# The first feed-forward in three parts instead of two, with eight landing places for weights, products of ones ahead of the first weights, and another order of the first loads

## The chip, the cores and the metric

The kernel runs on the 8 cores of one Trainium2 chip. All run the same program and none waits for another; the chip has two dies of four cores each. The metric is the device time of the slowest core, in microseconds (us), as a median of several runs. The profile shows one execution, and its page the slowest core of it, here core 1.

Per core: TensorE (PE) multiplies matrices from SBUF into PSUM, VectorE (DVE), ScalarE (ACT) and GpSimd (POOL) work element by element, and SyncE (SP) issues nearly all transfers (DMAs) from HBM. Each engine runs its own instructions in order, and semaphores tie the engines together.

## The reference, cut to what matters

One encoder layer over 512 tokens of 1024 features, with a feed-forward at each end. What this case is about is the first one and the projection behind it:

```python
h = h + 0.5 * swiglu(rmsnorm(h, g_ffn1[l]), w1_gate[l], w1_up[l], w1_down[l])   # 1024 -> 2816 -> 1024

n = rmsnorm(h, g_mix[l])
p = n @ w_in[l]
q, k, v, f, gate_f, gate_a = jnp.split(p, split_at, axis=-1)
y_f = fourier_mixer(f) @ w_fourier_branch[l]
y_a = gqa_axial_attention(q, k, v, q_gain[l], k_gain[l], tables) @ w_attn_branch[l]
merged = jax.nn.sigmoid(gate_f) * y_f + jax.nn.sigmoid(gate_a) * y_a
h = h + merged @ w_out[l]
h = h + memory_cross_attention(...)
h = h + 0.5 * swiglu(rmsnorm(h, g_ffn2[l]), w2_gate[l], w2_up[l], w2_down[l])
```

`swiglu(x)` is `(silu(x @ w_gate) * (x @ w_up)) @ w_down`. Inputs and weights are float32.

## The kernel before, in words

Every core computes the first feed-forward and the keys and values for all 512 tokens; from the queries on it works on its own 64 tokens alone. All weights come from one array, `stream`, cut into 105 chunks of up to 128 x 2048 numbers (1 MB), in the order in which they are used. `CHUNKS` and `FIRST` name them: two chunks (gate, up) for each of the 11 pairs of hidden tiles (`gate_up1_0` to `gate_up1_10`), eight chunks for each half of the down projection (`down1_0_0` to `down1_1_3`, two chunks each), then `k`, `q0`, `q1`, `v`, `gf0`, `gf1`, `f0`, `f1` and so on to `down2_1`.

**Landing places.** SP issues the chunks in order (`load`, L406). The function `places` hands each chunk the place that has been free for longest, so a chunk waits until the chunk that lay in its place was used (`BEFORE`, semaphore `chunk_used`). Six places (`RING`) are there from the start; others (`SLOT_FREE`) are parts of SBUF that serve something else at first, and join the list at a named chunk once their former user is done: three of them at `gf0`, the others later. SP is one queue: behind a chunk that waits, all later ones wait too.

**Split weights.** For the first feed-forward, `k` and `v`, each number is split into a high and a low part. ACT copies a chunk to its high part in one of four buffers (`hi_through`, L494), DVE subtracts (`lo_through`, L799) and leaves the low part where the chunk landed, and PE makes three products for each pair of tiles: high by high, high by low, low by high (`product`, L358 to L360, 128 x 512 each).

**Start.** The first two chunks (gate and up of pair 0) and x come in quarters: 256 KB of gate weights, two x tiles (512 KB), 256 KB of up weights, and so on. ACT makes the high parts (`high` for x, which also needs the gains from its own queue), DVE the low ones (`low`), and PE works through k tile by k tile (`first_pair_by_k`). Then ACT squares x and DVE adds the squares up, and between the fourth and the fifth square both make the parts of chunk 2 (`if d == 3`).

**The two halves.** Each half has its gate and up products, pair by pair, with DVE, ACT and DVE finishing a pair (`gate_t`, `silu_t`, `up_t`, `ff_hi`, `ff_lo`), and then four down steps p, each for two tiles of h, which DVE adds to h from PSUM (`h<-ps_c`, `h<-ps_d`, L914). In the second half DVE and ACT also make the parts of the new h for the next stage (`x_parts`) and its squares.

**Behind it.** PE multiplies `k` (`project_new`), turns two tiles of h (`turn_features(0)` and `(1)`, L1333), multiplies `q0`, turns the row factors (`turn_factors`, L1340), multiplies the second chunk of `q0`, then `q1`, `v`, and later the rest. `q0` and what follows it, except `v`, is multiplied from the landed chunk itself, own tokens against 256 columns of weights (`piece`, L1298). Turned tiles of h go through PSUM to `h_turned`, which lies in F + 32 to F + 48 KiB of SBUF. The tables of the rotary embedding (`rope_cos`, `rope_sin`) are loaded over ACT's queue at the start of the second half. The last 13 chunks are the second feed-forward's down weights; the last unit, `down2_1`, has seven (4, 4, 4, 4, 2, 2, 2 tiles, 14 k tiles in the last five). After its last product some small steps on DVE, ACT and PE end the kernel with the store of the result.

## Time and profile before

| | |
|---|---|
| median of 3 runs | 577.79 us (576.76 to 578.07) |
| the profiled execution | 576.98 us |
| span of its slowest core (core 1) | 575.2 us |
| spans of all cores | 570.8 to 575.2 us |
| PE busy | 555.3 us (97%) |
| ACT, DVE, POOL busy | 172.4, 230.1, 19.5 us |
| DMA | 105.80 MB, mean 184 GB/s |
| mean granted clock, core by core | 0.995 to 0.999 |

The span is the time from a core's first instruction to its last; the device time of the same execution is 1.8 us longer than the longest span. A share of busy time says little here by itself: a PE instruction counts as busy from its start to its modelled end, and these overlap. A product of 128 x 512 on split weights starts 0.227 us after the one ahead of it and is booked with 0.39 us.

### The profile page before, as it was taken

To read this page: it belongs to the slowest core of one execution; us is meant where nothing else is said; L and a number is where in the kernel's file an instruction comes from. 1 tells how busy PE (TensorE), PEld (TensorE's weight loads), DVE (VectorE), ACT (ScalarE), POOL (GpSimd) and SP (SyncE) were. 2 spreads that over 40 slices of the span, in tenths; PEclk is the share of its full clock that TensorE was granted. 3 is DMA by queue.
4 is the path that set the end of the run, shared out by engine and by line. 5 is a ranking of instruction groups with operands and counts; after the bars stand their busy time and mean duration, and the time that the engine had idled before them with its cause. 6 is when DMAs were issued, how large, how long until landed. Compare 5 with 4: busy or idle time off the path is not lost.

```text
span 575.2 us, 7137 instructions; the slowest of 8 cores (570.8 to 575.2 us)
## 1 busy us (share of the span) xinstructions
PE 555.3 (97%) x3073; PEld 432.8 (75%) x3073; DVE 230.1 (40%) x279; ACT 172.4 (30%) x222; POOL 19.5 (3%) x29
## 2 busy tenths in 40 slices
PE   4999999999999999999999999999999999899976
PEld 3878888888888888888888888877875667656643
DVE  4576543542432322542641555567732132311101
ACT  4554311311322111321311333344753601400100
POOL 0000000000000000000000000100007110000000
PEclk9999999999999999999999999999999999999997
DMA  8972321211233242421211243499999999999993
GB/s 206 290 268 89 132 74 60 105 55 59 106 129 134 95 173 74 145 75 46 92 46 47 91 129 152 172 317 335 339 304 325 250 329 335 337 340 335 312 318 139
DMA packets 18175, 105.80 MB, mean 184 GB/s; under 512 B 2272, under 2 KB 2784, under 8 KB 7904
## 3 DMA queue, kind: packets, MB, share of 16 engines
q1 hardware_dynamic: 17424, 104.41, 55.2%
q10 hardware_dynamic: 720, 0.94, 0.5%
q8 instruction: 24, 0.39, 0.3%
q14 instruction: 7, 0.06, 0.0%
HBM read 105.08 MB, written 0.26 MB: 183 GB/s over the span
## 4 chain that ended last, share of the span: by engine, by line
PE 87%; DMA 9%; DVE 1%; SPq 1%; ACT 1%; issue 0%; DVEq 0%; ACTq 0%
PE ps_b L1298 13%; PE ps_a L359 7%; PE ps_a L358 7%; PE ps_a L360 7%; DMA raw<-stream 6%; PE ps_b L359 6%; PE ps_b L358 6%; PE ps_b L360 6%; PE ps_c L358 4%; PE ps_c L359 4%; PE ps_d L359 4%; PE ps_c L360 4%; PE ps_d L360 4%; PE ps_d L358 4%; DMA h<-xT 3%; PE ps_a L1420 1%
## 5 line engine op out<-in xcount | busy, mean ns | idle before, releaser
L494 ACT ACTIVATE w_hi<-raw 128x2048 fp32r<-128x2048 f32 (+3 forms) x46 | 68.5, 1497 | 65.9 <-PE ps_d L360 33.5
L799 DVE TENSOR_TENSOR w_lo<-raw,w_hi 128x2048 fp32r<-128x2048 f32 (+3 forms) x46 | 81.2, 1774 | 15.6 <-ACT w_hi L494 15.6
L358 PE MATMUL ps_a<-x_parts,w_hi 128*128 128x512 f32 x176 | 69.5, 395 | 7.9 <-DVE x_parts L816 7.9
L360 PE MATMUL ps_a<-x_parts,w_lo 128*128 128x512 f32 x176 | 69.0, 392 | 0.0
L359 PE MATMUL ps_a<-x_parts,w_hi 128*128 128x512 f32 x176 | 69.0, 392 | 0.0
L358 PE MATMUL ps_b<-x_parts,w_hi 128*128 128x512 f32 x160 | 62.7, 392 | 0.0
L359 PE MATMUL ps_b<-x_parts,w_hi 128*128 128x512 f32 x160 | 62.7, 392 | 0.0
L360 PE MATMUL ps_b<-x_parts,w_lo 128*128 128x512 f32 x160 | 62.6, 391 | 0.0
L1298 PE MATMUL ps_b<-raw,scaled 128*64 128x256 f32 (+1 forms) x448 | 49.9, 375 | 0.0
L358 PEld LDWEIGHTS ps_a<-x_parts,w_hi 128*128 128x128 f32 x176 | 33.4, 190 | 15.1 <-issue 8.1
L1298 PEld LDWEIGHTS ps_b<-raw,scaled 128*64 128x64 f32 x448 | 30.6, 137 | 15.1 <-issue 2.1
L799 DVE TENSOR_TENSOR up_t<-ps_b,row_factor 128x1024 f32<-128x1024 f32 x10 | 12.2, 1223 | 68.4 <-PE ps_b L360 68.4
L494 ACT ACTIVATE ff_hi<-up_t 128x1024 fp32r<-128x1024 f32 x11 | 11.7, 1063 | 91.8 <-DVE up_t L799 91.8
L359 PEld LDWEIGHTS ps_a<-x_parts,w_hi 128*128 128x128 f32 x176 | 33.3, 189 | 7.1 <-issue 0.2
L360 PEld LDWEIGHTS ps_a<-x_parts,w_lo 128*128 128x128 f32 x176 | 33.3, 189 | 7.0
L358 PEld LDWEIGHTS ps_b<-x_parts,w_hi 128*128 128x128 f32 x160 | 30.3, 189 | 6.4
L360 PEld LDWEIGHTS ps_b<-x_parts,w_lo 128*128 128x128 f32 x160 | 30.3, 189 | 6.3
L359 PEld LDWEIGHTS ps_b<-x_parts,w_hi 128*128 128x128 f32 x160 | 30.3, 189 | 6.3
L358 PE MATMUL ps_c<-ff_hi,w_hi 128*128 128x512 f32 x88 | 34.2, 389 | 0.0
L359 PE MATMUL ps_c<-ff_lo,w_hi 128*128 128x512 f32 x88 | 34.2, 389 | 0.0
L360 PE MATMUL ps_c<-ff_hi,w_lo 128*128 128x512 f32 x88 | 34.2, 389 | 0.0
L358 PE MATMUL ps_d<-ff_hi,w_hi 128*128 128x512 f32 x88 | 34.2, 389 | 0.0
(229 smaller groups left out, 751.1 us busy)
## 6 DMA issues: line engine op xcount, KB each, us to landing
raw<-stream SPq DMA_DIRECT2D x79, 1024.0 KB, 13.1
raw<-stream SPq DMA_DIRECT2D x8, 768.0 KB, 4.2
raw<-stream SPq DMA_DIRECT2D x8, 640.0 KB, 3.8
raw<-stream SPq DMA_DIRECT2D x8, 512.0 KB, 22.5
raw<-stream SPq DMA_DIRECT2D x8, 256.0 KB, 9.1
h<-xT SPq DMA_DIRECT2D x4, 512.0 KB, 9.8
mem<-memT SPq DMA_DIRECT2D x1, 1024.0 KB, 13.0
dft<-position_dft SPq DMA_DIRECT2D x1, 256.0 KB, 18.9
```

What stands on the lines that cost most here:

```text
L358: nc.tensor.matmul(out, a[0], b[0], start=start, stop=False)
L359: nc.tensor.matmul(out, a[0], b[1], start=False, stop=False)
L360: return nc.tensor.matmul(out, a[1], b[0], start=False, stop=stop)
L494: return nc.scalar.activation(out, in_, ACT.Copy, scale=scale)
L799: return nc.vector.tensor_tensor(out, a, b, op)
L1298: last = nc.tensor.matmul(unit_bank(u)[rows, :], stack[:, k, :], raw[SLOT[c]][:, first:first + cols], start=k == 0, stop=k == k_tiles - 1)
L1420: last = nc.tensor.matmul(zt_bank[:, d * P:(d + 1) * P], h_turned[:, 4 * half + d, k, :], dft[:, k, :], start=k == 0, stop=k == TOKEN_TILE ...
```

## The change

- **Three parts.** The first feed-forward goes in three parts of 4, 4 and 3 pairs (`PARTS`) instead of two halves of 6 and 5. The down weights of a part are one chunk for each step p (8 tiles, in the last part 6) instead of two, so there are 12 such chunks instead of 16, 101 chunks in all instead of 105. h is added to three times instead of twice. In the first down step of a part only the last two hidden tiles (`LATE`) wait for the last pair.
- **Landing places.** The hidden values of a part take 32 KiB instead of 48, and the 16 KiB that are left over (F + 32 to F + 48) are two more landing places: `RING` is 8. They are the places where `h_turned` lies later, so a chunk from `k` on that lies there is the last one in them (`TURNED_PLACES`), and the turns of h tiles 0 and 1 move behind the fourth k tile of `v`. `gf0` goes to the ring instead of to the first of the further places, which join at `gf1`. `q_hi` and `k_both` move too, and the place at 8 KiB (`raw_kib`) is now free after the last turn of h.
- **Rotary tables.** Their region holds hidden values in every part now, so their two loads move from ACT's queue at the start of the second half to the same queue behind the first feed-forward and the high part of `v`.
- **Start.** PE makes 14 products of `ones` by `ones` (128 x 128, into a PSUM bank that nothing reads) ahead of its first real one. x's first tile is loaded first and alone, then the gate quarter, the up quarter, and then x's second tile; ACT and DVE take tile 0 of x ahead of the weights.

The core of the diff:

```diff
+WARM_UP = 14
+
+
+PARTS = (range(0, 4), range(4, 8), range(8, FF_PAIRS))
+PART_TILES = tuple(2 * len(pairs) for pairs in PARTS)
+LAST = len(PARTS) - 1
+LATE = 2
 DOWN_PAIRS = D_TILES // 2
...
+for _h in range(len(PARTS)):
+    for _j in PARTS[_h]:
         _chunks(f"gate_up1_{_j}", (D_TILES, COLS), (D_TILES, COLS))
     for _p in range(DOWN_PAIRS):
-        _chunks(f"down1_{_h}_{_p}", (HALF_SPLIT[_h], COLS), (HALF_SPLIT[_h], COLS))
+        _chunks(f"down1_{_h}_{_p}", (PART_TILES[_h], COLS))
...
-RING = 6
+RING = 8
+TURNED_PLACES = 6, 7
...
-        free.append((b, c))
+        if not (c >= FIRST["k"] and b in TURNED_PLACES):
+            free.append((b, c))
...
-SLOT, BEFORE = places(RING, {FIRST["gf0"]: 3, FIRST["gf0"] + 3: 1, FIRST["yf0"] - 1: 3, FIRST["ya0"] + 1: 1, FIRST["ya1"]: 1,
+SLOT, BEFORE = places(RING, {FIRST["gf1"]: 3, FIRST["f1"]: 1, FIRST["yf0"]: 3, FIRST["ya0"] + 1: 1, FIRST["ya1"]: 1,
                              FIRST["ck0"]: 1, FIRST["cv"]: 2, FIRST["ffn2_1"]: 2, FIRST["ffn2_8"] + 1: 1})
...
-        ff_hi = at("ff_hi", [P, 12, TOKENS], F, F32R)
-        ff_lo = at("ff_lo", [P, 12, TOKENS], F + 24, F32R)
+        ff = at("ff", [P, max(PART_TILES), 2, TOKENS], F, F32R)
...
-        k_both = at("k_both", [P, 2, 2, TOKENS], 4, F32R)
-        q_hi = at("q_hi", [P, D_TILES, 2, OWN], 0, F32R)
+        k_both = at("k_both", [P, 2, 2, TOKENS], 0, F32R)
+        q_hi = at("q_hi", [P, D_TILES, 2, OWN], F + 12, F32R)
...
-        raw_kib = [*(16 + 8 * b for b in range(RING)), F + 24, hi_kib[2], hi_kib[3], hi_kib[0], X, X + 8, X + 16,
-                   hi_kib[1], F + 8, F + 32, 0, 8, F, F + 16, F + 40]
+        raw_kib = [*(16 + 8 * b for b in range(6)), F + 32, F + 40, F + 24, hi_kib[2], hi_kib[3], hi_kib[0], X, X + 8,
+                   X + 16, hi_kib[1], 8, F + 32, 0, F + 8, F, F + 16, F + 40]
...
         SLOT_FREE = dict(zip(range(RING, len(raw)), (
-            ("chunk_used", FIRST["k"]), ("chunk_used", HI_LAST[2] + 1), ("chunk_used", HI_LAST[3] + 1),
-            ("chunk_used", FIRST["k"] + 1), ("v_features", 1),
-            ("v_features", 2), ("v_features", 3), V_USED, ("q_lo", 2), ("zt_full", 2),
-            ("scores", N_HEADS // 2), ("scores", N_HEADS // 2), ("pv", N_KV), ("pv", N_KV),
-            ("chunk_used", FIRST["cv"] + 1))))
-
-        MEM_WITH = SLOT.index(15)
+            ("chunk_used", FIRST[f"gate_up1_{PARTS[LAST][0]}"]), ("chunk_used", HI_LAST[2] + 1),
+            ("chunk_used", HI_LAST[3] + 1), ("chunk_used", FIRST["k"] + 1), ("v_features", 1), ("v_features", 2),
+            ("v_features", 3), V_USED, ("h_turned", D_TILES), ("zt_full", 2), ("scores", N_HEADS // 2),
+            ("scores", N_HEADS // 2), ("pv", N_KV), ("pv", N_KV), ("chunk_used", FIRST["cv"] + 1))))
+
+        MEM_WITH = SLOT.index(17)
...
                 s = slice(QUARTER * p, QUARTER * (p + 1))
+                if p == 0:
+                    sp.dma_start(h[:, 0, :], xT[:, 0, :]).then_inc(x_loaded[0], 16)
                 sp.dma_start(raw[0][:, s], stream[0, :, s]).then_inc(first_loaded[p], 16)
-                sp.dma_start(h[:, 2 * p:2 * p + 2, :], xT[:, 2 * p:2 * p + 2, :]).then_inc(x_loaded[p], 16)
+                if p > 0:
+                    sp.dma_start(h[:, 2 * p:2 * p + 2, :], xT[:, 2 * p:2 * p + 2, :]).then_inc(x_loaded[p + 1], 16)
                 sp.dma_start(raw[1][:, s], stream[1, :, s]).then_inc(second_loaded[p], 16)
+                if p == 0:
+                    sp.dma_start(h[:, 1, :], xT[:, 1, :]).then_inc(x_loaded[1], 16)
...
+                if d == 0:
+                    high(0, G_FFN1, (x_loaded[0], 16))
...
-                high(d, G_FFN1, (x_loaded[d // 2], 16))
+                if d > 0:
+                    high(d, G_FFN1, (x_loaded[d if d < 2 else d // 2 + 1], 16))
...
-            for half in range(2):
-                if half == 1:
-                    act.wait_ge(S["chunk_used"], FIRST[f"gate_up1_{HALF_PAIRS[1][0]}"])
-                    act.dma_start(rope_cos[:, :], rope[0]).then_inc(S["rope_loaded"], 16)
-                    act.dma_start(rope_sin[:, :], rope[1]).then_inc(S["rope_loaded"], 16)
-                for j in HALF_PAIRS[half]:
+            for part, pairs in enumerate(PARTS):
+                for j in pairs:
                     c = FIRST[f"gate_up1_{j}"]
...
+                    two = slice(2 * (j - pairs[0]), 2 * (j - pairs[0]) + 2)
+                    copy(ff[:, two, 0, :], up_t[:, :, :]).then_inc(S["ff_hi"], 1)
                 for p in range(DOWN_PAIRS):
-                    hi_through(FIRST[f"down1_{half}_{p}"] + 3)
-                    if half == 1:
+                    hi_through(FIRST[f"down1_{part}_{p}"] + 2)
+                    if part == LAST:
                         if p == DOWN_PAIRS - 1:
...
+            act.wait_ge(S["chunk_used"], FIRST["k"])
+            act.dma_start(rope_cos[:, :], rope[0]).then_inc(S["rope_loaded"], 16)
+            act.dma_start(rope_sin[:, :], rope[1]).then_inc(S["rope_loaded"], 16)
...
-            act.wait_ge(S["h_turned"], 2)
+            turned_high(0)
+            turned_high(1)
...
+                if d == 0:
+                    low(0, 0, G_FFN1)
...
+                if d > 0:
+                    low(d, 0, G_FFN1)
...
+                    if j != pairs[-1]:
+                        lo_through(c + 3)
...
-                    c = FIRST[f"down1_{half}_{p}"]
-                    lo_through(c + 2)
+                    c = FIRST[f"down1_{part}_{p}"]
+                    lo_through(c + 1)
                     for m in range(2):
                         d = 2 * p + m
                         if m == 0:
-                            dve.wait_ge(S["down_tile"], DOWN_PAIRS * half + p + 1)
+                            dve.wait_ge(S["down_tile"], DOWN_PAIRS * part + p + 1)
                         else:
-                            dve.wait_ge(S["chunk_used"], c + 2)
-                        if half == 1:
...
+                        if part > 0:
+                            dve.wait_ge(S["h_new"], D_TILES * (part - 1) + d + 1)
...
+            pe.wait_ge(S["consts_set"], 1)
+            for _ in range(WARM_UP):
+                nc.tensor.matmul(ps_d[:, 0, 0:P], ones[:, :], ones[:, :], start=True, stop=True)
...
+                def down(p, k_ranges):
+                    c, out = FIRST[f"down1_{part}_{p}"], (ps_c, ps_d)[p % 2]
+                    for pairs_ready, k_range in k_ranges:
+                        pe.wait_ge(S["ff_lo"], pairs_ready)
+                        for m in range(2):
+                            for k in k_range:
+                                last = product(out[:, m, :], weight(c, k, m), (ff[:, k, 0, :], ff[:, k, 1, :]),
+                                               k == 0, k == tiles - 1)
+                            if m == 0 and k == tiles - 1:
+                                last.then_inc(S["down_tile"], 1)
+                    last.then_inc(S["chunk_used"], 1)
...
+                        pe.wait_ge(S["h_new"], D_TILES * part + 2 * p - 2)
+                    pe.wait_ge(*lo_ready(FIRST[f"down1_{part}_{p}"]))
+                    if p == 0:
+                        down(p, [(pairs[-1], range(tiles - LATE)), (pairs[-1] + 1, range(tiles - LATE, tiles))])
+                    else:
+                        down(p, [(pairs[-1] + 1, range(tiles))])
...
             pe.wait_ge(S["consts_loaded"], 32)
-            pe.wait_ge(S["h_new"], 2 * D_TILES)
-            turn_features(0)
+            pe.wait_ge(S["h_new"], len(PARTS) * D_TILES)
             pe.wait_ge(S["up_out"], FF_PAIRS)
-            turn_features(1)
...
             head_stat(1)
+            pe.wait_ge(S["taken"], 2)
+            turn_features(0)
+            pe.wait_ge(S["unit_out"], 2)
+            turn_features(1)
```

Where PE stands behind `k`. The first row of each piece is the last product of `k` (`ps_a`), L1298 (L1317 after) is a `q0` or `q1` piece, L1333 turns a tile of h, L1340 (L1359 after) turns the row factors. Before:

```order
L360 MATMUL ps_a<-x_parts,w_lo_159 128x512
L1333 MATMUL ps_d<-ident,h 128x128 [waits h_new,consts_loaded]
L1333 MATMUL ps_d<-ident,h 128x128 x3
L1333 MATMUL ps_b<-ident,h 128x128 [waits up_out]
L1333 MATMUL ps_b<-ident,h 128x128 x3
L1298 MATMUL ps_b<-raw_139,x_own 64x256 [waits x_own_made,raw_loaded3]
L1298 MATMUL ps_b<-raw_139,x_own 64x256 x7
L1340 MATMUL ps_c<-ident,row_factor 128x128 [waits n_factor]
L1340 MATMUL ps_c<-ident,row_factor 128x128 x3
L1298 MATMUL ps_b<-raw_140,x_own 64x256 [waits raw_loaded4]
L1298 MATMUL ps_b<-raw_140,x_own 64x256 x7
L1298 MATMUL ps_b<-raw_141,x_own 64x256 [waits h_turned_act,own_factor_out,raw_loaded5,token_factor_out,n_neg_half]
```

After:

```order
L363 MATMUL ps_a<-x_parts,w_lo_160 128x512
L1317 MATMUL ps_b<-raw_138,x_own 64x256 [waits raw_loaded3,up_out,x_own_made,h_new,consts_loaded]
L1317 MATMUL ps_b<-raw_138,x_own 64x256 x7
L1359 MATMUL ps_c<-ident,row_factor 128x128 [waits n_factor]
L1359 MATMUL ps_c<-ident,row_factor 128x128 x3
L1317 MATMUL ps_b<-raw_139,x_own 64x256 [waits raw_loaded4]
L1317 MATMUL ps_b<-raw_139,x_own 64x256 x7
L1317 MATMUL ps_b<-raw_140,x_own 64x256 [waits own_factor_out,raw_loaded5,token_factor_out,n_neg_half]
```

The four rows with `ident,h` are gone from between `k` and `q0`, so that `q0`, the turn of the row factors and `q1` stand directly behind `k`; the wait of `q1` for `own_factor_out` and `token_factor_out` is still there.

What SP issues from `k` on. Before, raw_136 to raw_141 are the six places of the ring and raw_142 and up the further ones; the rows are `k`, `q0` (2), `q1` (2), `v`, `gf0` (2), `gf1` (2), `f0`:

```order
L406 DMA raw_138<-stream 128x2048 [waits chunk_used]
L406 DMA raw_139<-stream 128x2048 [waits chunk_used]
L406 DMA raw_140<-stream 128x2048 [waits chunk_used]
L406 DMA raw_141<-stream 128x2048 [waits chunk_used]
L406 DMA raw_136<-stream 128x2048 [waits chunk_used]
L406 DMA raw_137<-stream 128x2048 [waits chunk_used]
L406 DMA raw_142<-stream 128x2048 [waits chunk_used]
L406 DMA raw_143<-stream 128x2048 [waits chunk_used]
L406 DMA raw_144<-stream 128x2048 [waits chunk_used]
L406 DMA raw_145<-stream 128x2048 [waits chunk_used]
L406 DMA raw_138<-stream 128x2048 [waits chunk_used]
```

After, raw_135 to raw_142 are the eight places of the ring and raw_143 and up the further ones; the rows are the same chunks:

```order
L409 DMA raw_137<-stream 128x2048 [waits chunk_used]
L409 DMA raw_138<-stream 128x2048 [waits chunk_used]
L409 DMA raw_139<-stream 128x2048 [waits chunk_used]
L409 DMA raw_140<-stream 128x2048 [waits chunk_used]
L409 DMA raw_141<-stream 128x2048 [waits chunk_used]
L409 DMA raw_142<-stream 128x2048 [waits chunk_used]
L409 DMA raw_135<-stream 128x2048 [waits chunk_used]
L409 DMA raw_136<-stream 128x2048 [waits chunk_used]
L409 DMA raw_143<-stream 128x2048 [waits chunk_used]
L409 DMA raw_144<-stream 128x2048 [waits chunk_used]
L409 DMA raw_145<-stream 128x2048 [waits chunk_used]
```

`q1`'s second chunk and `v` now land in the two new places, and `gf0` in the places of the down chunks of p = 2 and p = 3 of the last part. Before, `v` waits for the last chunk of the first feed-forward and `gf0` until all of it was used; after, it is the second chunk of `gf0` that waits for its last chunk.

## Rows read from the trace of the kernel before

**Rows 1.** page, part 2: busy share of DMA, 40 slices of 14.4 us.
```profile
DMA  8972321211233242421211243499999999999993
```

**Rows 2.** waits of PE: what for, us in total, times, longest.
```profile
PE ps_b L1298 <- DMA raw<-stream: 4.8, 3, 2.1
```

**Rows 3.** timeline of PE, end: start, us, instruction, count, idle before, releaser.
```profile
544.81 7.99 PE L1298 MATMUL ps_b<-raw,ff_own 128*64 128x256 f32 x72
553.71 1.95 PE L1298 MATMUL ps_b<-raw,ff_own 128*64 128x256 f32 x16 [0.90 <-DMA raw<-stream]
557.53 1.95 PE L1298 MATMUL ps_b<-raw,ff_own 128*64 128x256 f32 x16 [1.87 <-DMA raw<-stream]
561.54 7.96 PE L1298 MATMUL ps_b<-raw,ff_own 128*64 128x256 f32 x56 [2.07 <-DMA raw<-stream]
```

**Rows 4.** two stretches: busy us (count) by engine, PEclk, DMA share, GB/s.
```profile
380.00:540.00 160.00, 157.89 (x1247) 110.83 (x1247) 59.66 (x119) 53.96 (x108) 16.15 (x19) 1.00 1.00 322
560.00:570.00 10.00, 8.28 (x58) 4.76 (x58) 0.42 (x1) 0.00 (x0) 0.00 (x0) 0.83 0.53 200
```

**Rows 5.** line L406, issues of 370.8 to 372.5 us, time to landing.
```profile
L406 SPq DMA_DIRECT2D raw<-stream x3: 328/427/811, 370.9 to 372.1; - x3
...
DMA to landing us min/median/max: 4.8/7.3/10.2
```

**Rows 6.** line L406, issues of 385.2 to 500 us.
```profile
L406 SPq DMA_DIRECT2D raw<-stream x42: 327/328/1836, 385.4 to 497.7; - x42
...
DMA to landing us min/median/max: 9.7/16.0/31.2
```

**Rows 7.** line L406, the last issue.
```profile
L406 SPq DMA_DIRECT2D raw<-stream x1: 2592/2592/2592, 537.6 to 537.6; - x1
...
DMA to landing us min/median/max: 30.2/30.2/30.2
```

**Rows 8.** DMA issues: count, KB each, median us to landing.
```profile
rope_cos<-rope ACTq DMA_DIRECT2D x1, 256.0 KB, 5.7
...
final_gain_sb<-final_gain ACTq DMA_DIRECT2D x1, 256.0 KB, 10.3
```

**Rows 9.** timeline of PE: first products, first of chunk 2 (`ps_c`).
```profile
7.92 0.76 PE L358 MATMUL ps_a<-x_parts,w_hi 128*128 128x512 f32 x1 [7.92 <-DVE x_parts L816]
...
13.11 0.40 PE L358 MATMUL ps_a<-x_parts,w_hi 128*128 128x512 f32 x1
...
31.95 0.39 PE L360 MATMUL ps_b<-x_parts,w_lo 128*128 128x512 f32 x1
32.39 0.50 PE L358 MATMUL ps_c<-x_parts,w_hi 128*128 128x512 f32 x1
```

**Rows 10.** timeline of DVE, low part of chunk 2.
```profile
30.04 2.29 DVE L799 TENSOR_TENSOR w_lo<-raw,w_hi 128x2048 fp32r<-128x2048 f32 x1 [0.97 <-ACT w_hi L494]
```

**Rows 11.** core 0: PE, first product; DVE, low part of chunk 2.
```profile
9.88 0.77 PE L358 MATMUL ps_a<-x_parts,w_hi 128*128 128x512 f32 x1 [9.88 <-DVE x_parts L816]
...
26.59 2.29 DVE L799 TENSOR_TENSOR w_lo<-raw,w_hi 128x2048 fp32r<-128x2048 f32 x1 [0.97 <-ACT w_hi L494]
```

**Rows 12.** timeline of PE behind `k`.
```profile
382.50 0.60 PE L1333 MATMUL ps_d<-ident,h 128*128 128x128 f32 x4
...
383.46 1.95 PE L1298 MATMUL ps_b<-raw,x_own 128*64 128x256 f32 x16
385.34 0.66 PE L1340 MATMUL ps_c<-ident,row_factor 128*128 128x128 f32 x4
```

**Rows 13.** timeline of DVE behind `k`.
```profile
384.70 2.28 DVE L799 TENSOR_TENSOR w_lo<-raw,w_hi 128x2048 fp32r<-128x2048 f32 x1
...
387.26 0.16 DVE L993 COPY token_factor<-ps_c 128x4 f32<-128x4 f32 x1
...
388.69 1.28 DVE L942 SCALAR_TENSOR_TENSOR partner<-partner,head_gain,rope_sin 128x1024 f32<-128x1024 f32 x1
```

**Rows 14.** timeline of DVE, low part of `k`.
```profile
366.11 2.29 DVE L799 TENSOR_TENSOR w_lo<-raw,w_hi 128x2048 fp32r<-128x2048 f32 x1 [4.19 <-ACT w_hi L494]
```

More of the change, by code:

```diff
@@ L870, in _ @@
             norm_factor(0)
-            for half in range(2):
-                for j in HALF_PAIRS[half]:
+            for part, pairs in enumerate(PARTS):
+                for j in pairs:
                     c = FIRST[f"gate_up1_{j}"]
@@ L919, in _ @@
                             add_squares(2 * p + m, 1)
[L920 removed]
+                    lo_through(c + 2)
             def head_cols(s):
```

68 lines of the change are left out of this document (20 added, 48 removed).

## The prediction

> **What bounds the kernel now.** I read the share of the DMA engines over the span first, then the waits of PE, then the end of PE's timeline, and last the loads one by one. The DMA engines are idle for most of the first feed-forward (shares of 1 to 5 tenths), and from the 27th slice on, from about 375 us, they are full to the last slice but one [rows 1]; from 380 to 540 us the share is 1.00 at 322 GB/s [rows 4]. PE waits for nothing that the profile books until 553 us, and then for three chunks of `down2_1`, 0.90, 1.87 and 2.07 us, 4.8 in all [rows 2, 3]. So two things run side by side: PE's own work, which has no hole in it, and the stream of weights, which fills the last 190 us and arrives last. The reader is to see that the stream, and not PE, sets the end, and that PE is only some 5 us behind it.
>
> Where does the full stretch begin? The last load that finds the engines idle is `v`'s, issued at 370.9 us as the first feed-forward's last chunk is used, and landed 4.8 us later, at 375.7; the one of 372.1 us (`gf0`'s second chunk) takes 10.2 us and lands at 382.3 [rows 5]. The last weights are issued at 537.6 and land 30.2 us later, at 567.8 [rows 7]. Between 375.7 and 567.8 come 61 chunks and `mem`: 192.1 / 62 = 3.1 us each.
>
> **The places.** After the change `q1`'s second chunk, `v` and `gf0`'s first wait for down steps 0, 1 and 2 of the last part, which are used 24.5, 16.3 and 8.2 us before its end (36 products of 0.227 us a step). They land in the idle stretch. The first load issued at the end of the feed-forward is now `gf0`'s second chunk: it lands at 375.7 instead of 382.3, 6.6 us earlier, and two chunks at the mean price say 6.2. I take 6.4 us for all that follows.
>
> Against this stand the rotary tables, 2 x 256 KB. They were loaded in idle time (5.7 us to landing) and now fall into the full stretch [rows 8]. By size they cost 0.5 x 3.1 = 1.6 us of the stream, at the price of a whole chunk 3.1; I take the middle, 2.4. The stream gains 6.4 - 2.4 = 4.0 us, bounds 3.1 to 4.8.
>
> It stays full only if loads are issued in time. From 385 to 500 us the shortest time from issue to landing is 9.7 us, against 4.8 on idle engines [rows 5, 6]. Landings 4 us earlier and a PE up to 1 us later leave 4.7: just enough, so I add nothing, and up to 1 us for the range. The place at 8 KiB now waits for the last turn of h, some 5 us after `q_lo`; its chunk waited longer than the shortest, and it is in that 1 us.
>
> **The end.** On core 1 the last weights land at 567.8 - 4.0 = 563.8. The last products after them, 8 of `x56`, take 8 x 0.111 = 0.9 us at the pace of 72 in 7.99: 564.7, against 569.5 now. PE's own limit is the other candidate. Without its waits it ends 4.84 us earlier. The 56 took 7.96 us where 0.111 each is 6.2, and the granted clock fell to a mean of 0.83 there, 1.2 GHz for a part of it, after three waits in 10 us [rows 3, 4]; without the waits I expect 2.4 GHz throughout, 1.7 us less. PE's limit is 569.5 - 4.84 - 1.7 + 0.7 (next paragraph) = 563.7. Both lie within a us, and the stream is last: 4.8 us off the end.
>
> **PE behind `k`.** The two turns between `k` and `q0` (two rows of x4, 0.96 us together) go behind `v`'s fourth k tile: no work saved. But they covered a wait. `q1` needs `token_factor`, which DVE makes at 387.26 to 387.42, right behind the low part of `v` [rows 13]. `q0` starts at 382.50 instead of 383.46, its two pieces and the turn of the factors take to 386.8 [rows 12], and PE then waits till 387.5: 0.7 us. Bounds 0 and 1.0 (all that the turns covered). Behind it PE waits in DVE's and ACT's chain with the same order as now.
>
> **The three parts.** The products are the same in number and size, so PE's work is unchanged at 0. Two handovers become three. In the last part 24 products (5.4 us) cover the last pair's ACT and DVE steps, and these are four instructions of 1.06 to 1.23 us with their hops, 5.0 us: cover, with 0.4 left. h is added to once more, 8 instructions of 0.69 us on DVE, beside PE. The last steps p are 8.2 us instead of 13.6, with the same parts of the new h to make: the low part of `k` now ends about 0.6 us before PE wants it, where it ended 2.5 us before (368.4 of 370.9) [rows 14]. I price all of it at 0, and at up to 1 us if that margin is gone.
>
> **The start.** The products of ones need only `ones`, so they start near 1 us. Now PE starts at 7.92 us and its thirteenth product at 13.11, 5.2 us for 12 products that take 2.7 later: 2.5 us on half the clock. With x's first tile alone in front, the first product can also start about 1 us earlier. But chunk 2 does not follow: PE starts it at 32.39, 0.2 us after it could (31.95 + 0.227), the moment its low part is done, 30.04 + 2.29 = 32.33 [rows 9, 10]. That chain runs from the last quarter of x through ACT and DVE and is not touched. So on core 1 the start gives 0 us. On core 0 PE starts at 9.88 and the low part is done at 28.9, so there up to 3 us are to be had [rows 11]; but it is not the slowest core.
>
> The Trainium skill says on this, in "TensorE: Matmul & The Clock Gate", Part 1, that the clock is held down by default and that activity releases it, and prices a cold start at the throttled time times half, which here is an estimate of 2.6 us. The rows agree on the size (2.5 us); by that rule the whole of it would come off the end, which is the first rival.
>
> **Sum.** -6.4 + 2.4 on the stream, 0 for parts and start, and a tail at full clock: 4.8 us less. The profiled execution took 576.98 us, 1.8 above its span, so 572.2. The median before is 577.79, 0.8 above that execution: 573.0 us.
>
> **Rivals.**
> Rival 1, the head start carries. The warm start helps where PE and not the low part of chunk 2 is last; if x's last quarter also lands 2 us earlier, as it does on core 0 by 3.5 us, all that follows moves by it: 571. For it: the low part of chunk 2 is done 3.5 us earlier on core 0 than on core 1 [rows 10, 11], so it is no fixed time. Against it: not a byte less is loaded ahead of that part.
> Rival 2, the stream does not gain. If the loads are limited by memory that the cores share, or run dry between 385 and 450 us, landings move by 1 to 2 us only; PE's limit is then not reached: 577.8 - 1.8 = 576. For it: the margin of 0 worked out above. Against it: 1.00 of the engines' time at 322 GB/s over 160 us.
> Rival 3, slower: the rotary tables come late. ACT issues them some 5.5 us after the end of the feed-forward, near 376.3, and DVE reads `rope_sin` at 388.69 [rows 13]: 12.4 us of room. The one such load in the full stretch took 10.3 us [rows 8]. If they wait behind SP's queue like its chunks (median 16.0, at most 31.2 us [rows 6]), each us beyond 12.4 delays keys and queries, and PE at the scores; PE has 1.0 us to the stream and 4.8 more to the time before. The kernel is slower than before from 12.4 + 5.8 = 18 us on; at 31.2 us it takes 577.8 + 13 = 591, less what DVE's idle time in that chain takes up.
> The Trainium skill, "DMA: Bandwidth & Descriptors", Queues, rings and completion order, has each DMA engine take turns between the queues that have work, packet by packet. By that rule the tables never wait behind SP's backlog, which is why rival 3 is small; the row of 10.3 us while SP's own last chunks took 30.2 agrees [rows 7, 8].
> That the change doesn't do what it says is no rival: the order of SP's loads shows `gf0` in the ring.
>
> **How the numbers follow.** 0.66 for the forecast, 0.13 for rival 1, 0.14 for rival 2, 0.04 for rival 3, 0.03 for a lost margin in the three parts on top of rival 2. The forecast's own range is 571.5 to 574.5 (3.1 to 4.8 on the stream, up to 1 us each for dry loads and the k margin). With rivals 1 and 2 it is 570.3 to 576.3. A measurement of this kernel can tell 0.2% (1.2 us) from no change. Forecast, rival 1 and half of rival 2 are faster: 0.87. The other half is the same, 0.08, and 0.05 is slower.
>
> **What would show it.** `gf0`'s second load is issued at the end of the first feed-forward and lands within 5 us. The last load lands near 563.8. No wait over 1 us in `down2_1`, and a clock of 1.00 there. PE waits 0.7 us at `q1`. On core 1 chunk 2 starts near 32.3 us as now, with waits of PE before it; on core 0 near 31. It is wrong if the rotary tables hold DVE up, if DMA shares below 1 appear between 385 and 450 us, or if PE waits in the third part.

## The result, and the profile after

| | before | after |
|---|---|---|
| median of 5 runs | 577.79 us | 574.87 us |
| ratio | | 0.9934 [0.9913, 0.9954] |
| profiled execution, span of its slowest core | 576.98, 575.2 (core 1) | 574.87, 573.1 (core 3) |
| spans of all cores | 570.8 to 575.2 | 566.5 to 573.1 |

In some executions the four cores of a die run at a lower granted clock and end later (two of the five after the change; the median of the other three is 574.07 us), and ratios and spans here and below leave such executions out.

By the ratio the kernel became 3.8 us faster, with 2.7 to 5.0 us as its interval (a second series of the same kernel, further down, gives 3.1 us); 4.8 us were forecast (573.0 us, range 570.3 to 576.3). The total is near, but it is put together otherwise than forecast. Core 1, on which the prediction was worked out, is no longer the slowest:

```profile
core 0: 567.3 us, clock 0.997
core 1: 571.8 us, clock 0.998
core 2: 569.8 us, clock 0.997
core 3: 573.1 us, clock 0.996
core 4: 566.5 us, clock 0.998
core 5: 570.8 us, clock 0.997
core 6: 571.9 us, clock 0.998
core 7: 567.0 us, clock 0.998
```

These are the spans and clocks by core. Against the spans before, cores 0, 4 and 7 gained 4.7, 5.4 and 6.4 us, core 1 gained 3.4, core 3 only 0.7 and core 5 nothing. First core 1, to be held against [rows 3, 4, 5, 7, 10, 12]. The end of PE's timeline:

```profile
545.51 9.72 PE L1317 MATMUL ps_b<-raw,ff_own 128*64 128x256 f32 x88
556.04 1.95 PE L1317 MATMUL ps_b<-raw,ff_own 128*64 128x256 f32 x16 [0.82 <-DMA raw<-stream]
558.52 1.95 PE L1317 MATMUL ps_b<-raw,ff_own 128*64 128x256 f32 x16 [0.53 <-DMA raw<-stream]
561.27 4.85 PE L1317 MATMUL ps_b<-raw,ff_own 128*64 128x256 f32 x40 [0.80 <-DMA raw<-stream]
```

PE still waits for the last weights there, 2.2 us instead of 4.8, and ends at 566.1 instead of 569.5. The stream, by stretches (busy us of PE, PEld, DVE, ACT, POOL, then granted clock, DMA share, GB/s):

```profile
420.00:440.00 20.00, 19.75 (x132) 12.20 (x133) 6.06 (x13) 7.88 (x18) 7.09 (x11) 1.00 0.99 295
440.00:460.00 20.00, 20.00 (x178) 13.30 (x176) 4.61 (x10) 10.73 (x22) 6.46 (x6) 1.00 0.90 237
460.00:540.00 80.00, 78.14 (x629) 52.81 (x627) 18.68 (x53) 13.29 (x35) 1.63 (x2) 1.00 1.00 341
```

The same two stretches of core 1 before:

```profile
420.00:440.00 20.00, 19.75 (x132) 12.03 (x132) 6.05 (x13) 7.70 (x18) 5.48 (x9) 1.00 1.00 316
440.00:460.00 20.00, 20.00 (x178) 13.21 (x176) 4.60 (x10) 11.14 (x22) 8.07 (x8) 1.00 0.98 266
```

From 440 to 460 us the DMA share falls to 0.90, where it was 0.98 before: the stream runs dry there for some 2 us in all, against 0.4 us before. The rate falls too, to 237 GB/s from 266, and from 420 to 440 it is 295 instead of 316 with the engines as busy as before. So the idle time is one part of what the stream loses here, and a lower rate of busy engines is another. Single loads of core 1, by the time of their issue; first `gf0`'s second chunk, then all from 424 to 444 us:

```profile
L409 SPq DMA_DIRECT2D raw<-stream x1: 327/327/327, 370.9 to 370.9; - x1
...
DMA to landing us min/median/max: 6.5/6.5/6.5
...
L409 SPq DMA_DIRECT2D raw<-stream x6: 327/328/328, 425.4 to 443.2; - x6
...
DMA to landing us min/median/max: 6.0/9.5/11.3
```

and the same stretch of the kernel before:

```profile
L406 SPq DMA_DIRECT2D raw<-stream x6: 327/328/328, 424.7 to 442.5; - x6
...
DMA to landing us min/median/max: 9.7/12.3/13.2
```

In both kernels these six loads are issued at the moment PE has used the chunk that lies in their place, and PE is 0.7 us later after the change (425.4 for 424.7). What the earlier stream gained was to work off its queue sooner, while these loads come no earlier: the least time to landing goes from 9.7 to 6.0 us. Followed along core 1, the stream is ahead of before by

| landing of | before | after | ahead |
|---|---|---|---|
| `gf0`, second chunk | 382.3 | 377.4 | 4.9 |
| `f0` (behind the rotary tables) | 393.0 | 389.6 | 3.4 |
| `ffn2_0`, first chunk | 464.9 | 464.6 | 0.3 |
| last chunk | 567.7 | 565.0 | 2.7 |

(issue plus time to landing: 370.9 + 6.5, 372.3 + 17.3, 449.2 + 15.4, 536.3 + 28.7 after). Nearly all of the head start is gone at `ffn2_0`. Of the 3.1 us lost between `f0` and `ffn2_0` the idle engines explain some 1.8 (0.01 and 0.10 of 20 us each, less 0.4 before); the rest is the lower rate, and why it is lower isn't shown. The rest of the gain came in the last 100 us: the last 34 loads land 2.95 us apart in the mean, 3.02 before.

Now core 3, the slowest. PE's waits, the low part of chunk 2 on DVE, and the stretch behind it:

```profile
PE ps_c L361 <- DVE w_lo L808: 2.5, 1, 2.5
...
32.76 2.29 DVE L808 TENSOR_TENSOR w_lo<-raw,w_hi 128x2048 fp32r<-128x2048 f32 x1 [0.97 <-ACT w_hi L502]
...
36.40:39.80 3.40, 3.40 (x10) 2.66 (x9) 2.23 (x4) 3.24 (x3) 0.00 (x0) 0.50 1.00 318
...
560.00:567.00 7.00, 7.00 (x68) 4.50 (x64) 0.61 (x2) 0.51 (x2) 0.00 (x0) 1.00 0.65 263
```

The low part is done at 35.05, where core 1 had it at 32.36, and at 32.33 before [rows 10]. PE waits 2.5 us for it, its clock then falls to 0.50 (1.2 GHz) for 3.4 us, and all that follows is some 4 us later than on core 1. At the end PE on core 3 has no hole, though its last weights land late too, at 566.2: this core ends 6.9 us after its last landing, core 1, with waits, 6.8 us. So PE and the stream end together there, both late by the start. Core 0 has the same low part at 28.75:

```profile
26.46 2.29 DVE L808 TENSOR_TENSOR w_lo<-raw,w_hi 128x2048 fp32r<-128x2048 f32 x1 [0.97 <-ACT w_hi L502]
```

### The profile page after: what moved, and what is told of

It reads as the page before. It is cut to its first block, busy times and chain, and to the rows that moved or that the text cites. A ratio compares the mean times of both kernels' runs of the same rounds, so it can differ in the third digit from the quotient of the medians.

```text
span 573.1 us, 7188 instructions; the slowest of 8 cores (566.5 to 573.1 us)
## 1 busy us (share of the span) xinstructions
PE 558.5 (97%) x3101; PEld 436.9 (76%) x3101; DVE 235.7 (41%) x283; ACT 171.7 (30%) x218; POOL 19.6 (3%) x29
## 4 chain that ended last, share of the span: by engine, by line
PE 91%; DMA 3%; DVE 2%; SPq 2%; ACT 1%; issue 0%; DVEq 0%; ACTq 0%
PE ps_b L1317 17%; PE ps_a L361 7%; PE ps_a L362 7%; PE ps_a L363 6%; PE ps_b L361 6%; PE ps_b L363 6%; PE ps_b L362 6%; PE ps_c L361 4%; PE ps_c L363 4%; PE ps_c L362 4%; PE ps_d L361 4%; PE ps_d L363 4%; PE ps_d L362 4%; DMA raw<-stream 3%; PE ps_d L1340 1%; PE ps_a L1439 1%
## 5 line engine op out<-in xcount | busy, mean ns | idle before, releaser
L502 ACT ACTIVATE w_hi<-raw 128x2048 fp32r<-128x2048 f32 (+2 forms) x42 | 67.9, 1622 | 57.2 <-PE ps_c L363 31.5
L808 DVE TENSOR_TENSOR w_lo<-raw,w_hi 128x2048 fp32r<-128x2048 f32 (+2 forms) x42 | 81.0, 1929 | 8.9 <-ACT w_hi L502 8.9
L1317 PE MATMUL ps_b<-raw,scaled 128*64 128x256 f32 (+1 forms) x448 | 49.9, 375 | 0.0
L1317 PEld LDWEIGHTS ps_b<-raw,scaled 128*64 128x64 f32 x448 | 30.6, 137 | 15.1 <-issue 2.1
L550 ACT ACTIVATE silu_t<-gate_t 128x1024 f32<-128x1024 f32 x11 | 11.7, 1061 | 92.1 <-DVE gate_t L808 92.1
L502 ACT ACTIVATE ff<-up_t 128x1024 fp32r<-128x1024 f32 x11 | 11.7, 1062 | 91.1 <-DVE up_t L808 91.1
L361 PE MATMUL ps_c<-ff,w_hi 128*128 128x512 f32 x88 | 34.2, 389 | 0.0
L362 PE MATMUL ps_c<-ff,w_hi 128*128 128x512 f32 x88 | 34.2, 389 | 0.0
L363 PE MATMUL ps_c<-ff,w_lo 128*128 128x512 f32 x88 | 34.2, 389 | 0.0
```

What stands on the lines that cost most here:

```text
L361: nc.tensor.matmul(out, a[0], b[0], start=start, stop=False)
L362: nc.tensor.matmul(out, a[0], b[1], start=False, stop=False)
L363: return nc.tensor.matmul(out, a[1], b[0], start=False, stop=stop)
L502: return nc.scalar.activation(out, in_, ACT.Copy, scale=scale)
L550: nc.scalar.activation(silu_t[:, :, :], gate_t[:, :, :], ACT.Silu).then_inc(S["silu"], 1)
L808: return nc.vector.tensor_tensor(out, a, b, op)
```

## The experiments

"Mean", "slowest" and "fastest" are spans over the cores of an execution, averaged over executions (63 of before, 3 to 10 of the others; 5 of the changed kernel, from a second series). Each ratio is to runs of before in the same series. Two kernels of different series are compared by their ratios, and a difference between two such ratios is known to some 0.2 to 0.3% (1.3 to 1.8 us).

| kernel | ratio to before | mean | slowest | fastest |
|---|---|---|---|---|
| before | 1 | 573.0 | 575.8 | 570.0 |
| start alone | 0.9982 [0.9970, 0.9995] | 570.5 | 574.6 | 565.9 |
| ones alone | 0.9999 [0.9979, 1.0018] | 572.8 | 575.7 | 569.8 |
| parts alone | 0.9973 [0.9960, 0.9986] | 571.8 | 574.2 | 569.3 |
| without the ones | 0.9961 [0.9936, 0.9986] | 570.4 | 573.7 | 567.4 |
| the changed kernel again | 0.9946 [0.9928, 0.9964] | 569.1 | 572.5 | 566.7 |
| held to six places | 1.0019 [0.9998, 1.0040] | 572.3 | 577.3 | 566.9 |
| tables late, in before | 1.0028 [1.0014, 1.0041] | 574.7 | 577.4 | 571.0 |
| factors first | 0.9934 [0.9913, 0.9955] | 568.4 | 571.4 | 565.7 |
| chunk 2 earlier | 0.9960 [0.9938, 0.9982] | 569.4 | 572.8 | 566.4 |
| both | 0.9930 [0.9912, 0.9949] | 568.6 | 571.2 | 565.8 |
| dose, changed kernel | 1.0117 [1.0091, 1.0143] | 579.8 | 583.1 | 577.0 |
| dose, before | 1.0134 [1.0105, 1.0164] | 581.6 | 584.2 | 578.8 |

**Start alone.**

```diff
+if p == 0: sp.dma_start(h[:, 0, :], xT[:, 0, :])      # ahead of the quarters; tile 1 behind the up quarter
+for _ in range(14): nc.tensor.matmul(ps_d[:, 0, 0:P], ones[:, :], ones[:, :], start=True, stop=True)
```

> The kernel before with the change's first loads (x's first tile ahead, gate quarter, up quarter, x's second tile) and the 14 products of ones; two halves, six places, tables in the first feed-forward as before. My theory (the slowest core is held by the low part of chunk 2, which waits for x's last quarter): the first real product starts 1 to 3 us earlier on every core, chunk 2 starts as early as its low part allows, near 32.3 us on the late cores and up to 3 us earlier on the others, and the slowest core's time moves by 0 to -1 us: 576.8 to 577.8. Rival (the head start carries to the end and is most of the 2.9 us that the whole change gained): -2 to -3 us, 575 to 576. Either way the stream's landings at the end move by no more than the end of the first feed-forward does.

576.61 us against 577.61, by the ratio 1.0 us, which is what my theory said and not the rival's 2 to 3. But the rival has a part: the mean core gained 2.4 us, the slowest only 1.2. On the slowest core of the profile (core 4, 575.9) PE again waits for chunk 2's low part and for the last weights:

```profile
PE ps_b L1312 <- DMA raw<-stream: 3.0, 4, 1.4
PE ps_c L358 <- DVE w_lo L807: 2.0, 1, 2.0
```

**Parts alone.** The changed kernel with the old first loads and no ones (the two lines above taken out).

> The changed kernel with the first loads in the old order and without the products of ones; three parts, eight places, tables behind the first feed-forward as changed. My theory (the places free the stream, 2.7 us at core 1): -2.5 to -4 us against before, 574 to 575, and the first feed-forward ends near 370.9 on core 1 as before; the q1 wait of 0.8 us is there on all cores. Rival (the start is most of the gain): 0 to -1 us, 577 to 578. A further rival, that the start edit costs time on the core that has x last (core 3 of the changed kernel, 2.5 us of waiting for the low part of chunk 2): then this kernel is faster than the changed one, below 574.

575.96, 1.6 us less than before: too little for my theory and too much for the rival. The third idea is refuted: this kernel is not below the changed one. So the parts, places and late tables together bring 1.6 us (0.8 to 2.3), and the start edit on top of them as much again, 0.9973 to 0.9946, which is known to some 1.3 us only; the mean span falls by 2.7 with it (571.8 to 569.1), clear of noise.

**Held to six places.**

```diff
+if RING <= c <= FIRST["gf0"] + 1:
+    sp.wait_ge(S["chunk_used"], min(c - 6 + 1, FIRST["k"]))
```

> The changed kernel, but each load up to gf0's second chunk also waits until the chunk six places ahead of it was used (at latest the start of k), so that the stream behind the first feed-forward begins as with six places; all else as changed, the rotary tables in the full stretch too. My theory: the last landing on core 1 goes from 565.0 back by 5 to 6 us, to about 570, PE waits 4 to 6 us at the last unit, and the time is 578 to 580, a little above before, since the tables' share of the stream (1.6 to 3.1 us) has nothing against it. Rival (places don't matter, the stream is limited elsewhere): within 1 us of the changed kernel, 574 to 576.

The ratio is 0.73% or 4.2 us above the changed kernel's. The last landing on core 1 is at 570.0, and PE waits 5.4 us for the last weights there, both as expected:

```profile
PE ps_b L1319 <- DMA raw<-stream: 5.4, 4, 2.4
```

The two places are worth some 4 us, the largest single term, and without them the change is no gain in the time. Some of it may be PE's: on four cores it waits 1.1 to 1.4 us at `q1` in this kernel, instead of 0.53.

**The tables late, in the kernel before.** ACT loads `rope_cos` and `rope_sin` behind the first feed-forward, where the changed kernel does.

> The kernel before, with the rotary tables (2 x 256 KB) loaded by ACT after the first feed-forward, where the changed kernel has them. My theory (they take their share of the full stretch): the last landing moves from 567.7 by +1.6 to +3.1 us and the time by the same, 579.4 to 580.9; DVE does not wait for them. Rival A (they are small beside 62 MB and fill gaps): within 0.6 us of before. Rival B (they come late and hold DVE up): DVE waits for a DMA ahead of the product with rope_sin and PE at the scores, over +3 us.

579.32, +1.6 us [+0.8, +2.4]. Rival A's 0.6 us is outside the interval. Of rival B one half is there, against my theory: DVE waits for `rope_sin` on six of the eight cores, 1.4 to 3.3 us. Core 1:

```profile
393.16 1.28 DVE L941 SCALAR_TENSOR_TENSOR partner<-partner,head_gain,rope_sin 128x1024 f32<-128x1024 f32 x1 [3.25 <-DMA rope_sin<-rope]
```

The other half is not: between 392 and 440 us PE has the same one short wait as before (0.25 us, near 422) on all cores. So DVE's wait did not reach PE there, and the 1.6 us are hardly this wait.

**The changed kernel again, and three edits of it.**

> The changed kernel itself, to stand beside the three edits of it in the same series. Expected: 2.5 to 4 us under before, 573.5 to 575. My theory of what limits it: the six landing places of before are one bound less, but from 425 to 445 us every load is issued at the moment PE uses an older chunk, so what counts there is PE's time, and PE's time is that of the end of the first feed-forward plus the wait at q1.

574.56, as expected.

```diff
-lo_through(FIRST["v"])
 dve.wait_ge(S["rf_turned"], 1)
 ... own_factor and token_factor copied ...
+lo_through(FIRST["v"])
```

> The changed kernel with DVE's copies of the row factors (own_factor, token_factor) ahead of the low part of v instead of behind it. My theory: the wait of PE at q1 (starts 0.91 us apart on all eight cores) goes or falls to 0.2 us, PE is 0.7 us earlier from there on, the loads of 425 to 445 us are issued 0.7 us earlier, and the time falls by 0.5 to 0.8 us against the changed kernel, since places and PE's limit both move. Rival (the end is set by the rate of the stream from gf0 on): 0 on the time, +-0.2 us. Second rival: the low part of v gets late and PE waits for it instead, 0.2 to 0.5 us worse.

573.86 us. The wait is gone. PE behind `k` on core 1 of the changed kernel, and then of this one:

```profile
385.09 1.95 PE L1317 MATMUL ps_b<-raw,x_own 128*64 128x256 f32 x16
387.56 1.95 PE L1317 MATMUL ps_b<-raw,x_own 128*64 128x256 f32 x16 [0.53 <-DVE token_factor L1006]
```

```profile
385.85 3.67 PE L1317 MATMUL ps_b<-raw,x_own 128*64 128x256 f32 x32
```

`q1` runs on directly behind `q0`. Mean span and median fell by the same 0.7 us, the amount of the expectation, but 0.9934 and 0.9946 lie within each other's intervals. So the trace shows that the wait is gone, and the times don't show what that is worth.

```diff
 add_squares(d, 0)          # and in the same way square(d, ...) on ACT
-if d == 3:
+if d == 1:
     lo_through(2)
```

> The changed kernel with the high and low parts of chunk 2 made behind the second square of x instead of the fourth, on ACT and DVE. My theory (the start of chunk 2 on the cores that have x late is what the slowest core pays): there chunk 2 starts 1 to 1.7 us earlier, T (the end of the first feed-forward) follows, and the time falls by 1 to 1.7 us; on cores where PE is last (30.6 us) nothing changes, as long as the row factor, which comes from the squares, is not late. Rival (start does not carry): 0. Second rival: the squares end 0 to 1 us later, the row factor comes late for gate_up of pair 1, and PE waits there.

Ratio 0.9960 (the changed kernel 0.9946): no gain, the theory missed. On the slowest core of the profile (core 2) ACT now waits for chunk 2 itself:

```profile
29.05 1.92 ACT L502 ACTIVATE w_hi<-raw 128x2048 fp32r<-128x2048 f32 x1 [0.75 <-DMA raw<-stream]
```

and the low part is done at 33.3, no earlier than in other executions. So with the squares out of the way the load of chunk 2 itself is what comes late on this core. On core 1 PE lost 3.1 us elsewhere, before 23.6 us, waiting for a low part of the first two chunks.

> Both edits together. My theory: they add, since each moves PE's own time: -1.5 to -2.5 us against the changed kernel, 572 to 573. If the stream's rate sets the end, about 0.

573.89 us, 0.9930: not 572 to 573, but equal to the factors alone. The second edit adds nothing, and the 0.7 us of the first lie within the noise here too.

**A dose of PE time, in both kernels.** 24 more products of 64x256 ahead of `gf0`'s first; each repeats that first product and is overwritten by it.

```diff
+if u == UNIT["gf0"] and i == 0:
+    for _ in range(24):
+        nc.tensor.matmul(unit_bank(u)[LOW, :], stack[:, 0, :], raw[SLOT[c]][:, 0:cols], start=True, stop=True)
```

> The changed kernel with 24 more products of 64x256 on PE right ahead of gf0's first (the same first product again, overwritten, so nothing is computed otherwise): 24 x 0.122 = 2.9 us of PE's time, and nothing on the stream itself. My theory (behind gf0 the loads are issued at the moment PE uses older chunks, so the stream hangs on PE there): the loads of 425 to 445 us are issued 2.9 us later, the last landing moves by 2 to 3 us, and the time by the same: 576.5 to 577.5. Rival (the stream sets its own pace from gf0 on, and PE's 2.9 us fall into its waits at the last unit): 0 to +1 us.

> The kernel before with the same 24 products ahead of gf0's first. There the shortest time from issue to landing in 425 to 445 us was 9.7 us, against 6.0 in the changed kernel, so the stream has some 3.7 us of backlog there. My theory: the backlog takes up the dose, and the last landing moves by 0 to 1 us: 577.5 to 578.5. Rival (both kernels hang on PE alike): +2 to +3 us, 579.5 to 580.5.

The dose itself was mis-sized. Both kernels show it as 10.4 us, not 2.9. The price of 0.122 us was that of one row of the profile, and a product has two; and with all products into the same half the rows start 0.216 us apart. Core 1 of the changed kernel with the dose (47 of its 48 rows; the last one stands behind the first row of `gf0` itself):

```profile
412.91 10.36 PE L1313 MATMUL ps_b<-raw,x_own 128*64 128x256 f32 x47
```

So the numbers expected don't apply, and what can be read is where the dose ends up. The changed kernel pays all of it: its ratio goes from 0.9946 to 1.0117, 9.9 us. Before pays 7.7 us (1.0134). On the slowest core of each PE still waits for the last weights, in the changed kernel and in before:

```profile
PE ps_b L1321 <- DMA raw<-stream: 3.1, 4, 1.4
```

```profile
PE ps_b L1302 <- DMA raw<-stream: 2.7, 3, 1.2
```

Had the dose made only PE later, it would have used up these waits first (4.8 us on core 1 of before, 2.2 of the changed kernel). It didn't: the last landings on the slowest cores moved to 577.1 and 576.3, so the stream came later with PE, in both. That is my theory for the changed kernel, and for before more the rival's than mine. The least time to landing between 395 and 455 us on core 1 of before fell from 9.7 to 4.8, so a backlog was there and was used up; whether it absorbed more than the changed kernel's did is not settled, as 9.9 and 7.7 us are each known to some 1.8 us. With PE this late the two kernels are equally fast, 1.0117 and 1.0134.

**Which half of the start.** Before with the 14 products of ones alone, and the changed kernel without them.

> The kernel before with the 14 products of ones alone, the first loads in the old order. It tells apart which half of the start edit does what. If the products carry the gain: twelve products take 2.7 to 4 us instead of 5.2, the mean span over the cores falls by 1 to 2 us and the slowest core by 0 to 1, as with both edits (mean -2.4, time -1.0). If the order of loads does: 0, and the clock falls again before the first weights, since they come 8 to 10 us into the run and the ones end near 5.

> The changed kernel without the products of ones, the first loads in the new order. If the order carries the start's gain: within 0.5 us of the changed kernel, 574 to 575, with the first product near 7.5 us and the two cores of a pair as far apart as in the changed kernel (4 to 6 us at the last landing). If the products do: 1 to 1.5 us slower, 575.5 to 576, and close to the three parts alone (575.96), with the cores of a pair about 2.5 us apart.

The ones alone bring nothing, in the time or in the mean (572.8 for 573.0). Core 3 of that run, PE's timeline, and the clock (0.50 in the second stretch):

```profile
0.99 5.67 PE L1244 MATMUL ps_d<-ones 128*128 128x128 f32 x28 [0.99 <-POOL ones L434]
10.39 0.77 PE L358 MATMUL ps_a<-x_parts,w_hi 128*128 128x512 f32 x1 [3.73 <-DVE x_parts L816]
...
5.90:9.10 3.20, 0.76 (x7) 0.57 (x6) 0.69 (x1) 0.99 (x2) 0.00 (x0) 1.00 0.98 348
9.20:15.90 6.70, 5.51 (x13) 4.43 (x14) 6.17 (x10) 6.09 (x11) 0.00 (x0) 0.50 1.03 293
```

On this core the ones raise the clock at 5.8 us, PE idles until 10.4 us for its first operands, and the clock is down again; so it goes on cores 5 and 6. On core 4 it falls at 13.1 us. On the other four it stays up from the ones on, and still nothing is gained. Core 0 of that run:

```profile
8.47 0.47 PE L358 MATMUL ps_a<-x_parts,w_hi 128*128 128x512 f32 x1 [2.73 <-DVE x_parts L816]
12.06 0.50 PE L358 MATMUL ps_b<-x_parts,w_hi 128*128 128x512 f32 x1 [1.97 <-DVE w_lo L799]
```

PE makes its first six products fast and then waits 2.0 us for the low part of the up quarter, on core 7 2.7 us. So in the old order of loads a faster PE waits for operands. In the new order they come sooner: on core 1 of the changed kernel the first product starts at 7.06, on the full clock (its second 0.31 us on), and without the ones at 6.68 on half of it (0.56 us on):

```profile
7.06 0.47 PE L361 MATMUL ps_a<-x_parts,w_hi 128*128 128x512 f32 x1 [0.27 <-issue]
7.37 0.39 PE L362 MATMUL ps_a<-x_parts,w_hi 128*128 128x512 f32 x1
```

```profile
6.68 0.76 PE L361 MATMUL ps_a<-x_parts,w_hi 128*128 128x512 f32 x1 [6.68 <-DVE w_lo L808]
7.24 0.63 PE L362 MATMUL ps_a<-x_parts,w_hi 128*128 128x512 f32 x1
```

On top of the three parts the order takes the mean span from 571.8 to 570.4, and the ones take it to 569.1; both steps are clear of noise. The ones bring their 1.3 us only with the new order. The slowest core goes from 574.2 to 573.7 and 572.5, and the ratios, 0.9973, 0.9961 and 0.9946, don't tell neighbours apart. My expectation that the cores of a pair stay as far apart without the ones came true in part: 3.3 us, against 3.9 in the changed kernel and 2.4 in parts alone.

**Who loses what the others gain.** The spans say it. Take from each core's span the mean of its execution, and correlate two cores over the executions: before, the two cores of a pair (0 and 1, 2 and 3, 4 and 5, 6 and 7) have -0.53 in the mean of the four pairs, any other two -0.08 (eight unrelated numbers, less their mean, would give -0.14); in start alone -0.90 and -0.02, in the changed kernel -0.68 and -0.04. The cores of a pair are 2.6 us apart before, 4.7 in start alone, 3.9 in the changed kernel, 2.4 in parts alone. So a pair shares something, and the start edit sets its two cores further apart. In the changed kernel's own profile one load shows it, `gf0`'s second chunk, issued as the first feed-forward ends; core 0, which is there first, and then core 1 at 370.9 as shown above with 6.5:

```profile
L409 SPq DMA_DIRECT2D raw<-stream x1: 327/327/327, 369.0 to 369.0; - x1
...
DMA to landing us min/median/max: 4.8/4.8/4.8
```

Over the four pairs the same load takes 4.8 to 5.0 us on the core that is there first and 6.4 to 6.6 on its partner. In the profile of the second series it is 4.9 and 6.2 to 7.1, again for all four. The Trainium skill, "Trainium Architecture — The Big Picture", The hierarchy (trn2), lets two neighbouring cores share one stack of HBM, the pairs being those that the spans show. That is in keeping with it; no run here had one core of a pair idle, so the cause of the sharing isn't shown.

## Why the prediction was right, and where not

The time fell into the range and the sign was right, but the sum was put together wrongly: the stream was to give 4.0 us and the start nothing, and measured it is 1.6 us (0.8 to 2.3) for parts, places and tables, and 1.6 for the start, known to some 1.3.

- **Places, -6.4 us: mis-sized.** The order of the loads was as told, but `gf0`'s second chunk landed at 377.4, not 375.7. The time to landing of 4.8 us came from a core that was the first of its pair; core 1 now is the second and needs 6.5. Held to six places the kernel loses 4.2 us, with the new start.
- **Tables, +2.4 us: probably too high.** +1.6 us [+0.8, +2.4] measured in before; on core 1 the lead falls by 1.5 between `gf0` and `f0`. That is their size, 0.5 of a chunk of 3.1, which was the lower bound.
- **Loads in time from 385 to 500 us, 0 (up to 1 us): this step failed.** It counted 9.7 - 4 - 1 = 4.7 us left, against 4.8 on idle engines, called that just enough and priced it at nothing. But the loads from 425 to 443 us hang on PE and are issued 2.2 to 4.6 us apart, so a lead over PE only fills the places sooner. The least time to landing fell to 6.0 us, the share of the engines to 0.90 (the prediction's own sign of being wrong, a share below 1 between 385 and 450 us), and the lead at `ffn2_0` was 0.3 us. The dose shows that a later PE makes the stream later. Rival 2 named this cause ("run dry") and beside it memory that the cores share, which would fit the lower rate of busy engines and isn't tested. Its price was 576, and parts alone took 575.96; but it was meant for the whole change, so that the two are this near is luck.
- **The end, -4.8 us: -3.4 on core 1,** with waits of 2.2 us left where none over 1 us and 563.8 for the last landing were forecast (565.0). The gain of the clock in the tail came: the 40 rows of 561.27 take 4.85 us, 0.121 each, where 56 took 7.96 before, 0.142 each.
- **PE behind `k`, 0.7 us: right.** All eight cores have the wait, 0.53 us as the profile books it, and the loads from 425 us on, which wait for PE, are issued 0.7 us later. But it was placed beside the stream's path; since the stream hangs on PE behind `gf0`, it belongs in the sum. With the factors first the wait is gone; the time was 0.7 us less, within the noise.
- **Three parts, 0:** the low part of `k` on core 1 is done at 370.2, 0.7 us before PE wants it (0.6 forecast). No wait of PE is booked there.
- **The start, 0 on core 1: right for core 1, wrong for the kernel.** Chunk 2 started at 32.42 (32.3 forecast) on core 1 and at 30.6 on core 0. The step that failed was the assumption that core 1 stays the slowest. Which core of a pair is late changes from execution to execution; the start lowers the mean by 2.4 us and the slowest by 1.2. So rival 1, the head start carries, came true in part.
- **The rule on the cold clock** (the Trainium skill, "TensorE: Matmul & The Clock Gate", Part 1) gave an estimate of 2.6 us for the cold start. The runs here show less: without the ones the mean span is 1.3 us higher, and the time 0.9 us, which is within the noise. In the old order of loads the ones gave nothing.
- **Rival 3** didn't occur in the time, but by luck. On core 1 DVE takes the product with `rope_sin` at 388.76 without a wait. The load took 15.1 us there, more than the 12.4 us of room that were counted, and was saved by ACT, which issued it at 372.2 and not near 376.3; it landed 1.4 us before DVE wanted it, on core 6 0.4 us. In before with the tables late, ACT issued them later (from 375.6 us on) and DVE waited on six cores. The price of rival 3 was too high as well: DVE's waits of up to 3.3 us did not reach PE. The prediction also concluded, from the rule on queues that it cites, that the tables never wait behind SP's backlog. The measurement doesn't bear that out: SP's chunks issued at 371.8 and 372.3 on core 1 took 14.9 and 17.3 us, and the table of a quarter of their size, issued between them on the other queue, 15.1.

The two large errors cancel in part: 2.4 us less from the stream, 1.6 more from the start. That the total came this near is luck. Open is why the stream on core 1 gained 2.4 us after 465 us, at 2.95 us a load; the neighbour that ends earlier (core 0, 567.3) would fit, but nothing tests it. Open too is which of the start's loads set how late x's last quarter is on the second core of a pair.

## What to carry to other kernels

A stream that starts earlier keeps its lead only until its places are full; from then on it moves at the pace at which the multiplying engine frees them, so look for the stretch where loads are issued at the moment of a release, and count there what delays PE. Where the metric is the slowest of several cores, work the sum out for the core that will be the slowest afterwards, and look at mean, slowest and fastest together: an edit can take 2.4 us off the mean and 1.2 off the slowest. Products that warm the clock are worth something only if the operands of the real work come soon enough behind them. And look at every core before you say that a wait isn't there: with the late tables the slowest core had none and six others had one.

## What the runs showed of the hardware

- Two neighbouring cores tend to have opposite spans: a correlation of -0.53 in 63 executions of before, and -0.39 (tables late), -0.49 (parts alone) to -0.90 (start alone) in the other kernels with five or more executions; other cores don't (-0.01 to -0.15). The ones alone are an exception (0.01), which I can't explain.
- A clock raised by products of ones can fall again when PE idles: on core 3 of ones alone the clock was up from 5.8 to 9.2 us, with an idle stretch of 3.73 us ahead of the first product, and at 1.2 GHz until 16 us. After the wait of 2.5 us on core 3 of the changed kernel it was down for 3.4 us, after the wait of 1.5 us on core 1 it stayed up. But it also stayed up over the wait of 2.7 us on core 0 of ones alone, so the length of the wait alone doesn't decide it.
- Repeated products of 64 columns that all write the lower 64 rows take 0.43 us each (10.4 / 24). The same products, when they write the lower and the upper rows in turn, take 1.95 us for 8, 0.24 each: with the halves in turn nearly two go in the time of one, and the rows of the two halves overlap in the trace. The dose also repeats one pair of operands, so the halves are not the only difference.
- A table of 256 KB on ACT's queue, issued at 372.2 us between two chunks of 1 MB on SP's queue, took 15.1 us to land, as long as these (14.9 and 17.3).
